# Triangular inverses in a hybrid-attention block: whole 128x128 merge steps become packed 32x32 blocks and two block steps

## What was changed

Up to blocks of 32, only the four 32x32 diagonal blocks of each matrix are kept, packed side by side in `m` and, transposed, in `mt`. The four lower levels (2, 4, 8, 16) multiply each diagonal block in its own 32x32 diagonal tile of the array, four small products per head instead of one whole product, and VectorE transposes `m` into `mt` in place of TensorE's turn and ScalarE's copy. The two upper levels (32 and 64) become four batches (c, d, e, f) of small products that give the blocks of the transposed inverse directly; ScalarE and VectorE place them. The start of a round makes `mt` from the transposed triangle and `m` by a VectorE transposition, so that `rwkv` no longer computes the untransposed triangle on TensorE. The number of pace points per round stays 12. The diff is cut: the old body of `Inverter` stands above, and lists of constants, buffers and semaphores are left out.

```diff
--- before.py
+++ after.py
@@ -1333,7 +1333,8 @@
 O_GL = O_SZ + S_W
 N_IN = O_GL + 3 * D
 QUAD = 4
-LEVELS = (2, 4, 8, 16, 32, 64)
+LOW = (2, 4, 8, 16)
+INVERSE_POINTS = 2 * len(LOW) + 4
 class Inverter:
@@ -1341,80 +1342,182 @@
...
+    B = 32
+    def __init__(self, nc, ph, C, banks, mT):
+        self.nc, self.C, self.mT = nc, C, mT
+        self.xb, self.yb = banks[0:2], banks[2:4]
+        self.join1T = ph.sb("inv_join1T", [P, self.B])
+        self.eye = ph.sb("inv_eye", [P, self.B])
+        self.joins = ph.sb("inv_joins", [P, len(LOW), self.B // 2])
+        self.m = ph.sb("inv_m", [P, 2, QUAD, self.B])
+        self.mt = ph.sb("inv_mt", [P, 2, QUAD, self.B])
         self.x = ph.sb("inv_x", [P, 2, QUAD * P // 2])
...
+        self.a = ph.sb("inv_a", [P, 2, QUAD, P // 2])
+        names = ("own", "begun", "x_full", "x_done", "y_full", "y_done", "t_done", "c_full", "c_done", "d_full", "a_done", "diag_done",
+                 "off_done", "e_full", "e_done", "f_full", "done")
+        self.s = {n: ph.sem("inv_" + n) for n in names}
+        self.own = 0
...
+    def clear(self, dve):
+        self.link(dve, self.nc.vector.memset(self.mT[:, :, :], 0.0))
+        self.link(dve, self.nc.vector.memset(self.a[:, :, :, :], 0.0))
+    def begin(self, dve, i, lT):
+        V, s, B = self.nc.vector, self.s, self.B
+        for r in range(0, P, B):
+            j = self.join1T[r:r + B, :].unsqueeze(1).broadcast_to([B, QUAD, B])
+            last = V.tensor_tensor(self.mt[r:r + B, i, :, :], heads4(lT)[r:r + B, :, r:r + B], j, ALU.mult)
+        self.link(dve, last)
+        self.link(dve, V.tensor_tensor(self.mt[:, i, :, :], self.eye[:, :].unsqueeze(1).broadcast_to([P, QUAD, B]), self.mt[:, i, :, :], ALU.subtract))
+        V.transpose(self.m[:, i, :, :].rearrange("p h s -> p (h s)"), self.mt[:, i, :, :].rearrange("p h s -> p (h s)")).then_inc(s["begun"], 1)
+    def tensor(self, pe, rnd, lT, pace):
+        T, s, B, L, H = self.nc.tensor, self.s, self.B, len(LOW), P // 2
+        diagonal = [slice(r, r + B) for r in range(0, P, B)]
+        at = lambda rows, cols: (rows.start, cols.start)
+        first, second, third, fourth = diagonal
+        front, back = slice(0, H), slice(H, P)
+        for l, b in enumerate(LOW):
             step = lambda i: (rnd * L + l) * 2 + i
             for i in range(2):
...
                 if l:
...
+                    pe.wait_ge(s["y_done"], step(i) - 1)
+                else:
+                    pe.wait_ge(s["begun"], 2 * rnd + i + 1)
                 for h in range(QUAD):
...
+                    for q in diagonal:
+                        even = self.m[q, i, h, :].rearrange("p (n two b) -> p n two b", two=2, b=b)[:, :, 0, :]
+                        o = self.xb[i][q, h * B // 2:(h + 1) * B // 2].rearrange("p (n b) -> p n b", b=b)
+                        last = T.matmul(o, lT[i][q, h * P + q.start:h * P + q.stop], even, start=True, stop=True, tile_position=at(q, q))
+                last.then_inc(s["x_full"], 1)
             pace.pe(pe)
             for i in range(2):
...
+                pe.wait_ge(s["x_done"], step(i) + 1)
                 if l:
...
+                    pe.wait_ge(s["t_done"], step(i) - 1)
                 for h in range(QUAD):
...
+                    hc = slice(h * B // 2, (h + 1) * B // 2)
+                    for q in diagonal:
+                        last = T.matmul(self.yb[i][q, hc], self.mt[q, i, h, :], self.x[q, i, hc], start=True, stop=True, tile_position=at(q, q))
+                last.then_inc(s["y_full"], 1)
             pace.pe(pe)
+        end = lambda i: (rnd * L + L - 1) * 2 + i + 1
+        for i in range(2):
+            pe.wait_ge(s["y_done"], end(i))
+            for h in range(QUAD):
+                hc = slice(h * B, (h + 1) * B)
+                for q, o in ((first, second), (third, fourth)):
+                    last = T.matmul(self.xb[i][o, hc], lT[i][q, h * P + o.start:h * P + o.stop], self.m[q, i, h, :], start=True, stop=True,
+                                    tile_position=at(q, o))
+            last.then_inc(s["c_full"], 1)
+        pace.pe(pe)
+        for i in range(2):
+            n = 2 * rnd + i + 1
+            pe.wait_ge(s["c_done"], n)
+            pe.wait_ge(s["t_done"], end(i))
+            for h in range(QUAD):
+                hc = slice(h * B, (h + 1) * B)
+                T.matmul(self.yb[i][second, hc], self.mt[second, i, h, :], self.x[second, i, hc], start=True, stop=True, tile_position=at(second, second))
+                T.matmul(self.yb[i][third, hc], self.x[fourth, i, hc], self.mt[fourth, i, h, :], start=True, stop=True, tile_position=at(fourth, third))
+                last = T.matmul(self.yb[i][first, hc], self.x[second, i, hc], self.mt[second, i, h, :], start=True, stop=True, tile_position=at(second, first))
+            last.then_inc(s["d_full"], 1)
+        pace.pe(pe)
+        for i in range(2):
+            n = 2 * rnd + i + 1
+            pe.wait_ge(s["a_done"], n)
+            pe.wait_ge(s["diag_done"], rnd + 1)
+            for h in range(QUAD):
+                last = T.matmul(self.xb[i][back, h * H:(h + 1) * H], lT[i][front, h * P + H:(h + 1) * P], self.a[front, i, h, :], start=True, stop=True,
+                                tile_position=at(front, back))
+            last.then_inc(s["e_full"], 1)
+        pace.pe(pe)
+        for i in range(2):
+            n = 2 * rnd + i + 1
+            pe.wait_ge(s["e_done"], n)
+            pe.wait_ge(s["off_done"], n)
+            for h in range(QUAD):
+                last = T.matmul(self.yb[i][front, h * H:(h + 1) * H], self.x[back, i, h * H:(h + 1) * H], self.mT[back, i, h * P + H:(h + 1) * P],
+                                start=True, stop=True, tile_position=at(back, front))
+            last.then_inc(s["f_full"], 1)
+        pace.pe(pe)
+    def vector(self, dve, rnd, pace, between=None):
+        V, s, B, L, H = self.nc.vector, self.s, self.B, len(LOW), P // 2
+        for l, b in enumerate(LOW):
+            step = lambda i: (rnd * L + l) * 2 + i
             for i in range(2):
...
+                dve.wait_ge(s["x_full"], step(i) + 1)
+                j = self.joins[:, l, :].unsqueeze(1).broadcast_to([P, QUAD, B // 2])
+                V.tensor_tensor(self.x[:, i, 0:QUAD * B // 2].rearrange("p (h s) -> p h s", h=QUAD),
+                                self.xb[i][:, 0:QUAD * B // 2].rearrange("p (h s) -> p h s", h=QUAD), j, ALU.mult).then_inc(s["x_done"], 1)
             pace.dve(dve)
             for i in range(2):
...
+                dve.wait_ge(s["y_full"], step(i) + 1)
+                even = self.m[:, i, :, :].rearrange("p h (n two b) -> p (h n) two b", two=2, b=b)[:, :, 0, :]
+                V.tensor_tensor(even, even, self.yb[i][:, 0:QUAD * B // 2].rearrange("p (n b) -> p n b", b=b), ALU.subtract).then_inc(s["y_done"], 1)
+            for i in range(2):
+                dve.wait_ge(s["y_done"], step(i) + 1)
+                V.transpose(self.mt[:, i, :, :].rearrange("p h s -> p (h s)"), self.m[:, i, :, :].rearrange("p h s -> p (h s)")).then_inc(s["t_done"], 1)
             pace.dve(dve)
             if between:
                 between(l)
...
+        for i in range(2):
+            dve.wait_ge(s["c_full"], 2 * rnd + i + 1)
+            V.tensor_scalar(self.x[:, i, 0:QUAD * B], self.xb[i][:, 0:QUAD * B], -1.0, None, ALU.mult).then_inc(s["c_done"], 1)
+        pace.dve(dve)
+        for i in range(2):
+            dve.wait_ge(s["d_full"], 2 * rnd + i + 1)
+            V.tensor_copy(self.a[B:2 * B, i, :, 0:B], self.yb[i][B:2 * B, 0:QUAD * B].rearrange("p (h s) -> p h s", h=QUAD)).then_inc(s["a_done"], 1)
+        pace.dve(dve)
+        if between:
+            between(L)
+        for i in range(2):
+            dve.wait_ge(s["e_full"], 2 * rnd + i + 1)
+            V.tensor_scalar(self.x[H:P, i, :], self.xb[i][H:P, 0:QUAD * H], -1.0, None, ALU.mult).then_inc(s["e_done"], 1)
+        pace.dve(dve)
+        if between:
+            between(L + 1)
+        pace.dve(dve)
+    def scalar(self, act, rnd, pace, between=None):
+        copy, s, B, L, H = self.nc.scalar.copy, self.s, self.B, len(LOW), P // 2
+        byh = lambda t: t.rearrange("p i (h s) -> p i h s", h=QUAD)
+        for l in range(L):
+            pace.act(act, 2)
             if between:
                 between(l)
+        act.wait_ge(s["y_done"], 2 * L * (rnd + 1))
+        copy(self.a[0:B, :, :, 0:B], self.m[0:B, :, :, :])
+        copy(self.a[B:2 * B, :, :, B:2 * B], self.m[B:2 * B, :, :, :])
+        act.wait_ge(s["t_done"], 2 * L * (rnd + 1))
+        for r in range(0, P, B):
+            last = copy(byh(self.mT[r:r + B, :, :])[:, :, :, r:r + B], self.mt[r:r + B, :, :, :])
+        last.then_inc(s["diag_done"], 1)
+        pace.act(act)
+        for i in range(2):
+            act.wait_ge(s["d_full"], 2 * rnd + i + 1)
+            for r in (0, 2 * B):
```

(121 more changed lines are left out.)

## What the kernel has to compute

```python
def gated_delta_rule_chunked(q, k, v, beta, g):
    ...
    lower = jnp.einsum('nbhcd,nbhsd->nbhcs', k_beta, k) * decay_strict
    eye = jnp.eye(GDN_CHUNK, dtype=q.dtype)
    t_mat = lax.linalg.triangular_solve(eye + lower, jnp.broadcast_to(eye, lower.shape),
                                        left_side=True, lower=True)
    u = jnp.einsum('nbhcs,nbhse->nbhce', t_mat, v * beta[..., None])
    ...

def rwkv7_scan(r, w, k, v, kk, a):
    ...
    def step(state, xs):
        r_t, w_t, k_t, v_t, kk_t, a_t = xs
        sa = jnp.einsum('bhvk,bhk->bhv', state, -kk_t)
        state = (state * w_t[:, :, None, :] + sa[..., None] * (kk_t * a_t)[:, :, None, :]
                 + v_t[..., None] * k_t[:, :, None, :])
        return state, jnp.einsum('bhvk,bhk->bhv', state, r_t)
```

## Baseline

| | |
|---|---|
| median of 3 runs | 2508.36 us (2504.12 to 2508.44) |
| profiled execution, its own time | 2510.97 us |
| its span in the trace | 2509.2 us |
| PE busy, TensorE matmul | 2348.8 us (94%), 12028 instructions |
| DVE busy, VectorE | 1614.4 us (64%) |
| ACT busy, ScalarE | 1081.6 us (43%) |
| mean granted TensorE clock | 0.98 |
| matmuls of `Inverter` in `rwkv`, x, y and turn (L1366, L1377, L1384) | 47.5, 46.1 and 27.1 us busy |

### Its profile

One profiled execution on the slowest core, in us unless ns is written; L12 is line 12 of the kernel. 1 busy time (PEld: TensorE's weight loads), 2 busy tenths in 40 slices (PEclk: granted clock), 3 DMA queues, 4 the chain that ended last, 5 costly groups with the idle time before them and its releaser, 6 DMA issues.

```text
span 2509.2 us, 30750 instructions
## 1 busy us (share of the span) xinstructions
PE 2348.8 (94%) x12028; PEld 1961.5 (78%) x12028; DVE 1614.4 (64%) x2306; ACT 1081.6 (43%) x1490; POOL 114.8 (5%) x188
## 2 busy tenths in 40 slices
PE   7999899999999999999999888988999999979997
PEld 6889677877787887777777777876778887867876
DVE  5665756558884556589996855548743655457764
ACT  4444565454445554533335532334442222244443
POOL 0000000010000010000001000010100000010100
PEclk9999999999999999999999999999999999989999
DMA  7666248666786478665547432277683323266753
GB/s 229 190 188 192 93 159 295 205 206 236 254 287 217 158 249 306 190 237 185 193 151 248 141 126 88 73 295 239 232 300 94 101 80 127 89 244 218 260 181 128
DMA packets 222640, 481.90 MB, mean 192 GB/s; under 512 B 14880, under 2 KB 51472, under 8 KB 217760
## 3 DMA queue, kind: packets, MB, share of 16 engines
q1 hardware_dynamic: 200112, 372.91, 45.6%
q0 software_dynamic: 22384, 107.04, 11.7%
HBM read 422.50 MB, written 57.40 MB: 191 GB/s over the span
## 4 chain that ended last, share of the span: by engine, by line
PE 71%; DVE 14%; DMA 7%; ACT 4%; issue 3%; POOL 0%; ACTq 0%; SPq 0%; POOLq 0%; DVEq 0%
PE mm_acc L291 55%; DVE mm_lo L208 3%; DMA mm_raw<-in_w_in 2%; PE rwk_bank L1377 2%; PE rwk_bank L1366 2%; ACT mm_hi L201 1%; PE s_bu L2736 1%; PE s_y L2749 1%; PE gdn_bank L1377 1%; PE gdn_bank L1366 1%; DMA rwk_src<-rw_rh 1%; DVE gdn_cv L1730 1%; PE rwk_bank L1384 1%; DMA in_xt<-proj 1%; PE in_turn L374 1%
## 5 line engine op out<-in xcount | busy, mean ns | idle before, releaser
L208 DVE TENSOR_TENSOR mm_lo<-mm_raw,mm_hi 128x1024 fp32r<-128x1024 f32 (+4 forms) x672 | 792.8, 1186 | 500.7 <-ACT mm_hi L201 491.3
L201 ACT CAST mm_hi<-mm_raw 128x1024 fp32r<-128x1024 f32 (+4 forms) x672 | 681.5, 1018 | 832.7 <-PE mm_acc L291 789.9
L291 PE MATMUL mm_acc<-mm_hi,mm_aT_hi 128*128 128x512 f32 (+5 forms) x2208 | 880.2, 399 | 37.9 <-DVE mm_lo L208 31.0
L291 PE MATMUL mm_acc<-mm_hi,mm_aT_lo 128*128 128x512 f32 (+5 forms) x2208 | 853.5, 387 | 0.0
L291 PE MATMUL mm_acc<-mm_lo,mm_aT_hi 128*128 128x512 f32 (+5 forms) x2208 | 851.7, 386 | 0.0
L291 PEld LDWEIGHTS mm_acc<-mm_hi,mm_aT_hi 128*128 128x128 f32 x2208 | 422.5, 191 | 129.4 <-DVE mm_lo L208 43.0
L291 PEld LDWEIGHTS mm_acc<-mm_hi,mm_aT_lo 128*128 128x128 f32 x2208 | 421.5, 191 | 77.3
L291 PEld LDWEIGHTS mm_acc<-mm_lo,mm_aT_hi 128*128 128x128 f32 x2208 | 422.9, 192 | 67.7 <-issue 1.0
L291 PE MATMUL mm_acc<-mm_hi,in_yT_hi 128*128 128x512 f32 x256 | 101.7, 397 | 2.9 <-DVE mm_lo L208 2.9
L291 PE MATMUL mm_acc<-mm_hi,in_yT_lo 128*128 128x512 f32 x256 | 100.5, 393 | 0.0
L291 PE MATMUL mm_acc<-mm_lo,in_yT_hi 128*128 128x512 f32 x256 | 100.5, 392 | 0.0
(11 more groups left out here) (599 smaller groups left out, 2434.4 us busy)
## 6 DMA issues: line engine op xcount, KB each, us to landing
mm_raw<-in_w_in SPq DMA_DIRECT2D x384, 512.0 KB, 5.4
mm_raw<-in_w_out SPq DMA_DIRECT2D x96, 512.0 KB, 5.8
mm_raw<-in_w_in SPq DMA_DIRECT2D x72, 464.0 KB, 4.1
mm_raw<-in_w_branch SPq DMA_DIRECT2D x48, 512.0 KB, 5.4
proj<-mm_stage SPq DMA_DIRECT2D x46, 512.0 KB, 3.1
mm_raw<-in_w_in SPq DMA_DIRECT2D x32, 416.0 KB, 4.7
home_tab<-s5t_tab POOLq DMA_DIRECT2D x4, 2048.0 KB, 9.6
s_tab<-home_tab POOLq DMA_DIRECT2D x8, 1024.0 KB, 5.9
```

The costliest lines, as they stand in the source:

```text
L201: self.nc.scalar.copy(self.hi[:, c % RING, :, 0:t.w], self.raw[:, c % RAW, :, 0:t.w]).then_inc(self.hi_done, 1)
L208: self.nc.vector.tensor_tensor(self.lo[:, c % RING, :, 0:t.w], self.raw[:, c % RAW, :, 0:t.w], self.hi[:, c % RING, :, 0:t.w].bitcast(F32) ...
L291: last = nc.tensor.matmul(self.acc[s][m][:, 0:t.w], t.aT[a][:, k, m * P:(m + 1) * P], b[:, c % RING, k - k0, 0:t.w], start=(k == 0 and fir ...
```

## A guess before measuring

The prediction took TensorE to bound the stages where the change acts; 40 us from the batches + 3.6 from the dropped product + 7 of setup waits - 12 of new waits, about 38 us saved, gave 2470 us, between 2420 and 2530.

## On the chip

The edit saved 4.0% of the run time.

The changed kernel takes 2406.86 us (2403.41 to 2409.52, 4 runs) against 2508.2 us, a ratio of 0.9596 with a 95% interval of 0.9581 to 0.961: about 101 us, or 4%, faster. The prediction was 2470 us, with a range from 2420 to 2530.

The account below looks back on a forecast made before the run.

Parts of the forecast that it names:

- TensorE bounds the stages: In rwkv and gdn: TensorE is busy 251.5 of 268 us and 65.7 of 73 us, so its occupancy by the inverses sets time.
- A small load and matmul pair: In the inverses' 32x32 products: 30 ns a pair, 19.6 us per round, 6.6 us less than before, 40 us over six.
- The strongest way to the other side: In the inverses: small pairs at 56 ns, 35 us per round instead of 26.2, about 2563 us; chance of slower 0.23.
- The turn: TensorE's transposition in each inverse level: 0.87 us of the level's 4.36 us, to be removed.
- Setup waits: Waits at the setup of the inverses: to shrink by some 7 us, as part of TensorE's idle 16.5 us.
- new waits: Short batches c to f hanging on VectorE and ScalarE: about 2 us per round, 12 us in all, against the gain.
- the product that `rwkv` no longer computes: The untransposed product of rwkv, 0.45 us a chunk, goes eight times: 3.6 us saved.

## Review

### Why the kernel became faster, and why by more than forecast

The main cause is that the inverses take 17 us less of TensorE in each of six rounds (a round inverts eight matrices): 9.3 us instead of 26.2 in batches that do not wait, and 11.0 instead of 28.1 with their waits. Over the whole trace that is 65.9 us instead of 168.6, 103 us less, and the kernel became 101 us faster. It comes from small products on different 32x32 tiles of the array running at once: a load and matmul pair starts every 8.4 ns on four tiles, where a pair on one tile takes 31.6 ns and a whole 128x128 one took 108. The stages around the inverses were bound by TensorE, which had stream work for most gaps, so the saved time came out nearly whole: `rwkv` lost 72.0 us of TensorE busy time and 69.0 us of length.

- *"TensorE bounds the stages, so the time follows what the inverses occupy on it."* Right. With 24 us of additional VectorE instructions between the batches the kernel took 2410.75 us, 0.9603 of the kernel before where the change alone is at 0.9596. Taking only the transpositions on TensorE and their copies out of the kernel before cut TensorE's busy time by 37.8 us and the kernel by 40.
- *"A small load and matmul pair costs about 30 ns, 60 ns per product, 19.6 us per round."* This term was mis-sized, and it is nearly the whole error. The step that failed: I scaled a full-width pair, 108 ns, to a quarter of the columns, 27 ns, and charged that to TensorE for every pair, though I had just read, from products of another shape with 64 rows, that two row tiles in turn bring the interval from 108 to 56 ns. The price of 30 ns is about what one tile takes: with all small products of the lower levels on a single tile a pair took 31.6 ns. That the scaling came near it was partly luck, since products of 32 columns come out at 33 ns per tile, nearly the same as those of 16. Spread over tiles the price was divided by their number: 16.5 ns on two, 10.9 on three, 8.4 on four. With the same products in another order, four heads in a row on each tile, it was 20.5 ns and the kernel took 2445.88 us. At 8.4 ns the round is 9.3 us and not 19.6, 10 us less, and six rounds make the 62 us that were missing (101 measured, 38 forecast); the other errors are smaller and nearly cancel.
- *The strongest way to the other side, "small pairs issue no faster than 56 ns", 2563 us.* Refuted by the 8.4 ns. What came nearest was the kernel with one tile in use, 2513.62 us: without the overlap the change is worth nothing, partly, by estimate, because the granted clock averaged 0.86 in its `rwkv`.
- *The turn (TensorE's transposition of the eight matrices), 0.87 us in each of 36 levels, 31 us.* Too low: without it the kernel before was 40 us faster (32 to 47). The 36 turns occupy 40.5 us, since 11 of them followed the second product at once and waited for VectorE, 1.17 us each, and the last of each round held TensorE up for 1.76 to 2.01 us.
- *"Setup waits shrink by 7 us, new waits add 12."* The net was small, as forecast: TensorE's idle time in the two stages went from 45.8 to 47.5 us. The waits of batch f (the last products of a round) on VectorE, 4.6 us in four rounds of `rwkv`, are the largest new ones.

The gain by parts, each from the start of its products to the next start on TensorE, over the whole trace: the x and y batches (first and second product) of the four lower levels went from 84.9 to 37.0 us, 48 us; the two upper levels from 43.2 to 28.8 us, 14 us; the turns save 40 us; the product that `rwkv` no longer computes 3.6 us. A switch between stream and small tiles takes back part: the first x batch started 0.32 us after the start of the last stream matmul, where the first product of a batch in the kernel before followed in 0.23, and some 49 such switches make 4 us. Together these are 102 us. The parts were read from the traces; only the turns were taken out by themselves.

The Trainium skill, page "TensorE: Matmul & The Clock Gate", section "Part 3: Packing small matmuls — row/col tiling", says that matmuls on different tiles of the array run at once, each further one adding about 4 ns. This trace agrees that they overlap; its price per pair of load and matmul is 8.4 ns on four tiles.

### What to carry to other kernels

When a product is cut into pieces on several tiles of the array, find the time of a pair on one tile and divide by the number of tiles that are used in turn; the count of instructions alone says little. Take that time from a trace rather than from the columns: here it was 32 to 33 ns with 16 columns and with 32. Let consecutive products go to different tiles: the same products with four heads in a row on each tile cost 36 us of the 101. Where an engine with stream work for its gaps is the bound, price the change by what that engine is occupied, from the start of one batch to the start of the next, and count the batches that wait apart from those that do not: the turn took 0.87 us in the one and up to 2.01 in the other.

### What the runs showed of the hardware

- The interval of pairs on 32x32 tiles: 31.6 ns on one, 16.5 on two, 10.9 on three and 8.4 on four, in each case 32 to 34 ns over the number of tiles. One and four were seen with 16 columns, two and three with 32. Two of the three tiles use the same 32 rows of the array and overlap all the same.
- Tiles overlap well here where they alternate closely in TensorE's instructions. With eight pairs in a row on each tile the interval was 20.5 ns and not 8.4: only the last three pairs of a tile ran beside the first three of the next.
- The granted clock over `rwkv` was 0.97 with four tiles in close turn, 0.94 with eight pairs in a row on each tile, and 0.86 with all lower products on one tile. In one place of the last, 4.2 us of products on a single tile, with TensorE busy all the time, went ahead of a fall from 1.00 to 0.50, that is to 1.2 GHz, and the stream matmuls behind came 0.43 us apart instead of 0.23. That kernel lost some 30 us more in `rwkv` than its slower batches explain, which by estimate is this clock.
- After a stream matmul on the whole array the first product on a small tile started 0.32 us later, where a whole-array product started 0.23 us later.
